# Attention logits computed once per query tile, with the probabilities transposed by DMA, in a hybrid decoder block

### Which function is being tuned?

```python
D_MODEL, BATCH, SEQ = 1024, 16, 2048          # D_FF 2816, all inputs float32
def reference(x, ...):
    h = rms_norm(x, norm_mix_pre_g)
    mq, mk, mv, dq, dk, dv, ga, gb = split(h @ w_in)
    # A: 8 block-sparse heads of 64: each query attends to its own block of 256 keys (causal)
    #    and to the 3 past blocks whose mean key has the largest dot product with it; ALiBi bias
    ya = moba_attention(mq, mk, mv, moba_slopes)
    # B: 4 heads, each with two causal maps: (softmax(q1 k1) - lam * softmax(q2 k2)) @ v, v 128 wide
    yb = diff_attention(dq1, dq2, dk1, dk2, dv, lam, diff_slopes)
    yb = rms_norm(yb, diff_subln_g, SUBLN_EPS) * 0.8
    merged = sigmoid(ga) * (ya @ w_branch_a) + sigmoid(gb) * (yb @ w_branch_b)
    x = x + rms_norm(merged @ w_out, norm_mix_post_g)
    h = rms_norm(x, norm_ffn_pre_g)
    f = (silu(h @ w_gate) * (h @ w_up)) @ w_down
    return x + rms_norm(f, norm_ffn_post_g)
```

### Which lines change?

The key-major product is gone. Each row (128 queries of one map) has its logits made once, query-major, in pieces of up to 1024 keys in two PSUM banks. VectorE drains a piece to an f32 row in SBUF, negated, and the same instruction gives the running minimum of the negated logits. ScalarE takes the exponential of the whole row from SBUF, with that minimum as bias. A DMA on SyncE's queue transposes the bf16 row, 128 columns at a time, and the result is the stationary operand of the weighted sum. The y tiles go the same way, by DMA. Bias rows move to GpSimd's queue. The accumulators of both maps of a tile now share one bank, the difference of the maps is scaled by ScalarE and combined by VectorE. The order of tiles alternates short and long rows, and the scheduler makes an order for each engine.

```diff
+NROWS = 256
+NPIECES = 384
+S_SLOTS = {"large": 2, "small": 3}
+PROB_SLOTS = {"large": 3, "small": 3}
+PT_SLOTS = {"large": 3, "small": 2}
+def tile_order(first, g):
+    if first and g == 0:
+        return list(range(16))
+    if g == 7:
+        return [qt for i in range(8) for qt in (15 - i, 7 - i)]
+    return [qt for i in range(8) for qt in (i, 8 + i)]
...
     # Schedule
+        self.orders = {eng: [] for eng in ("pe", "act", "dve", "pool", "sp")}
+    def rank(self, eng, kind, t, step, start):
+        if eng == "pe":
+            return {"s": 5, "p": 4, "gate": 6, "nt": 7, "proj": 3}[kind]
+        if eng == "dve":
+            return {"fr": 6, "fs": 5, "fifo": 7, "nd": 8, "hs": 0.5, "lam": 0.4, "d": 3}[kind]
...
     # TensorE
-    def scores(seq, what):
-            for j, (col, q0, nq) in enumerate(u.parts):
-                ins = e.matmul(ps[:, sb, col:col + nq], lhsT=kx[0:82, kt * 128:(kt + 1) * 128],
-                               rhs=q[0:82, u.c * 256 + q0:u.c * 256 + q0 + nq], start=True, stop=not u.last)
+    def logits(seq, pi):
+            for c0 in range(k0, k1, 512):
+                c1 = min(c0 + 512, k1)
+                bank = 2 * (pi % 2) + (c0 - k0) // 512
+                ins = e.matmul(ps[:, bank, 0:c1 - c0], lhsT=q[0:80, qt * 128:(qt + 1) * 128],
+                               rhs=kx[0:80, c0:c1], start=True, stop=not diagonal)
+                if c0 == k0 and gp >= 2:
+                    ins._wait_ge(s_drn, gp - 1)
...
+    def weighted_sum(seq, i):
+            for kt in range(r.qt + 1):
+                ins = e.matmul(acc[:, c0:c0 + w], lhsT=PT[r.cls][r.pt_slot][:, kt, :], rhs=VV[g % 2][:, kt, v0:v0 + w],
+                               start=(a == 0 and kt == 0), stop=(a == 1 and kt == r.qt), skip_group_check=True)
+                if kt == 0:
+                    ins._wait_ge(*row_transposed(seq, i))
...
     # VectorE
-                ins = e.tensor_reduce(out=pmax[a][:, qt, pc:pc + 1], in_=ps[:, bank, 0:nk], axis=AX.X, op=ALU.max)
+        def drain(seq, pi):
+            ins = e.tensor_scalar(out=dst[:, 1024 * pc:1024 * pc + w],
+                                  in0=ps[:, 2 * (pi % 2):2 * (pi % 2) + 2, :].rearrange("p b n -> p (b n)")[:, 0:w],
+                                  scalar1=-1.0, scalar2=None if pc == 0 else NM[:, r.i % 16, 0:1],
+                                  op0=ALU.mult, op1=ALU.min, accum_out=NM[:, r.i % 16, pc:pc + 1])
...
     # ScalarE
-                    ins = e.activation(out=PBF[us % NPB][:, 0:w], in_=ps[:, us % 3, 0:w], func=AF.Exp)
+            ins = e.activation(out=PROB[r.cls][r.prob_slot][:, 0:r.width], in_=SROW[r.cls][r.s_slot][:, 0:r.width],
+                               func=AF.Exp, scale=-1.0, bias=NM[:, r.i % 16, r.npieces - 1:r.npieces])
+        def scaled_maps(seq, tile):
+            for m in range(2):
+                ins = e.activation(out=dUT[n % 2][:, m, :], in_=acc[:, 129 * m + 1:129 * m + 129], func=AF.Copy,
+                                   scale=rl[tile % 4][:, m:m + 1])
...
     # SyncE
+        def transpose_row(seq, i):
+            if r.prev_pt is not None:
+                e.wait_ge(s_pv, NROWS * seq + r.prev_pt + 1)
+            e.wait_ge(s_exp, gr + 1)
+            e.dma_start(out=PT[r.cls][r.pt_slot][:, 0:n, :], in_=PROB[r.cls][r.prob_slot][:, 0:r.width],
+                        transpose=True).then_inc(s_ptr[gr % 8], 16)
+        def y_out(seq, g, b):
+            e.dma_start(out=out, in_=YG[g % 2][:, 4 * b:4 * b + 4, :].rearrange("p t d -> p (t d)"),
+                        transpose=True).then_inc(s_yT[g % 2], 16)
...
     # GpSimd, after its steps of the attention
+            e.wait_ge(s_mb, 32 * seq + 1)
             for hf in range(2):
                 e.dma_start(out=woT[...], in_=w_out_r[...]).then_inc(s_wo, 16)
-            gate_up_weights(0)
-            gate_up_weights(1)
             for j in range(2, 8):
                 e.wait_ge(s_mb, 32 * seq + 4 * (j - 2) + 4)
                 merge_weights(j)
+            e.wait_ge(s_mb, 32 * (seq + 1))
+            gate_up_weights(0)
+            gate_up_weights(1)
```

More of the change, by code:

```diff
@@ L100, in head_slot @@
     return 4 + g // 2 if is_diff(g) else g // 2
[L103 to L118, removed]
@@ new lines, with __init__, make_rows @@
+class Row:
+    def __init__(self, i, tile, g, qt, a, first_piece):
+        self.i, self.tile, self.g, self.qt, self.a = i, tile, g, qt, a
+        self.width = 128 * (qt + 1)
+        self.first_piece = first_piece
+        self.npieces = 1 if qt < 8 else 2
+        self.cls = "small" if qt < 8 else "large"
+        self.starts_group = False
+        self.new_chunk = False
+        self.new_mask = False
+def make_rows(first):
+    rows, pieces, qts = [], [], []
+    used = {"small": [], "large": []}
+    for g in range(8):
+        order = tile_order(first, g)
+        qts.append(order)
+        chunk, masks = -1, set()
+        for pos, qt in enumerate(order):
+            for a in range(2):
+                r = Row(len(rows), 16 * g + pos, g, qt, a, len(pieces))
+                r.starts_group = pos == 0 and a == 0
+                if qt // 4 > chunk:
+                    r.new_chunk, chunk = True, qt // 4
+                if not is_diff(g) and qt >= 8 and (a, qt // 4) not in masks:
+                    r.new_mask = True
+                    masks.add((a, qt // 4))
+                n, before = len(used[r.cls]), used[r.cls]
+                r.s_slot, r.prob_slot, r.pt_slot = (n % S_SLOTS[r.cls], n % PROB_SLOTS[r.cls], n % PT_SLOTS[r.cls])
+                r.prev_s = before[n - S_SLOTS[r.cls]] if n >= S_SLOTS[r.cls] else None
+                r.prev_prob = before[n - PROB_SLOTS[r.cls]] if n >= PROB_SLOTS[r.cls] else None
+                r.prev_pt = before[n - PT_SLOTS[r.cls]] if n >= PT_SLOTS[r.cls] else None
+                before.append(r.i)
+                rows.append(r)
+                pieces += [(r, pc) for pc in range(r.npieces)]
+    assert len(rows) == NROWS and len(pieces) == NPIECES
+    return rows, pieces, qts
@@ L139, in opens @@
 def opens(step):
-    return step[0] in SINGLE or (step[0] in PARTS and step[3] == 0)
+    return step[0] not in PARTS or step[3] == 0
 def closes(step):
-    return step[0] in SINGLE or (step[0] in PARTS and step[3] == PARTS[step[0]] - 1)
+    return step[0] not in PARTS or step[3] == PARTS[step[0]] - 1
 def proj(kind, g, c):
     return [(kind, g, c, p) for p in range(PARTS[kind])]
[L151 to L156, removed]
 def early_steps():
@@ L164, in early_steps @@
     for i, steps in enumerate(passes):
[L165 to L171, removed]
+        slots[2 * i + 2] += steps
     return slots
@@ L191, with y_ready @@
 class Schedule:
-    SEM, TO_PSUM = 0.10, 0.27
-    PLACES = {True: (0.317, 1.56, 0.012, 23.136, 39.177, -0.179, 30.398, 63.033, 36.0, 71.935, 6.738, 31.512, 36.597, 40.001),
-              False: (0.273, 1.341, 0.009, 26.821, 41.385, 3.672, 38.37, 56.447, 42.332, 66.575, 6.894, 22.702, 39.679, 12.361)}
+    SEM, TO_PSUM = 0.08, 0.25
+    SLACK = {"pe": 0.05, "dve": 0.05, "act": 0.05, "pool": 0.0, "sp": 0.0}
+    AGE = 4.0
+    QK_FROM, QK_TO, V_TO = 0.02, 0.62, 0.80
+    MASKS_AT = 0.70
     def __init__(self, first):
         self.first = first
[L201 to L208, removed]
+        self.rows, self.pieces, self.qts = make_rows(first)
+        self.orders = {eng: [] for eng in ("pe", "act", "dve", "pool", "sp")}
+        self.clock = {eng: 0.0 for eng in self.orders}
+        self.used = {eng: 0.0 for eng in self.orders}
+        self.dma = 0.0
+        self.table, self.count = {}, {"act": 0, "dve": 0}
+        self.done = {}
+        self.free, self.holder = {6: 0.0, 7: 0.0}, {6: None, 7: None}
+        self.progress = 0.0
+        self.fifo = {"act": [], "dve": []}
         if not first:
             self.take_early()
-            self.busy["act"], self.busy["dve"], self.free[5] = 2.0, 5.1, 3.5
-            done = self.done
-            done["acc", 0], done["acc", 1] = 0.0, 3.5
+            self.clock["dve"] = 1.5
+        self.make_queues()
+    def y_ready(self, g, b):
+        return max(pos for pos, qt in enumerate(self.qts[g]) if qt // 4 == b)
     def register(self, step, bank):
@@ L230, in take_early @@
         for step in EARLY:
[L231 to L241, removed]
+            if opens(step):
+                bank = 13 - bank
+                self.register(step, bank)
@@ L243, in needs @@
     def needs(self, step):
         kind = step[0]
[L245 to L254, removed]
+        if kind == "s":
+            pi = step[1]
+            r, pc = self.pieces[pi]
+            c = r.qt // 4
+            out = [("q", r.g, c), ("k", r.g, c), ("bias", r.g)] if pc == 0 else []
+            if pi >= 2:
+                out.append(("d", pi - 2))
+            if not is_diff(r.g) and c >= 2:
+                out.append(("gm", r.g, r.a, c))
+            return out
@@ new lines, in needs @@
+        if kind == "d":
+            pi = step[1]
+            r, pc = self.pieces[pi]
```

(222 more changed lines are left out.)

802 lines of the change are left out of this document (389 added, 413 removed).

### Where does the old version spend its time?

The page is one execution under the profiler, slowest core; times in us unless marked ns, Lnnn a source line. Parts: engine busy times, 40 slices in busy tenths (PEclk is TensorE's granted clock), DMA queues, the critical chain, the costliest instruction groups (busy, mean ns, idle before and its releaser), DMA issues.

```text
span 2676.8 us, 48904 instructions; the slowest of 8 cores (2653.4 to 2676.8 us)
## 1 busy us (share of the span) xinstructions
PE 2570.4 (96%) x19360; PEld 1484.9 (55%) x19360; DVE 1481.6 (55%) x2890; ACT 1394.4 (52%) x2894; POOL 280.3 (10%) x366
## 2 busy tenths in 40 slices
PE   5999999998999999999989999999999999999998
PEld 3567777775444444444446677777654444444444
DVE  5888888785336532233257888887733383122112
ACT  5567878786225653244217878787752283112111
POOL 1010101110110011011001111020201001100100
PEclk9899999998999999999999999999889999999999
DMA  7111010603343998377231111132214269844532
GB/s 171 13 26 18 10 22 10 69 6 57 35 37 126 219 145 109 103 118 106 48 77 29 26 18 18 18 51 29 33 32 40 24 206 159 118 100 96 73 46 101
DMA packets 228943, 183.47 MB, mean 69 GB/s; under 512 B 107818, under 2 KB 198444, under 8 KB 228716
## 3 DMA queue, kind: packets, MB, share of 16 engines
q0 software_dynamic: 199712, 87.05, 28.4%
q1 hardware_dynamic: 29004, 93.29, 11.0%
HBM read 233.52 MB, written 33.55 MB: 100 GB/s over the span
## 4 chain that ended last, share of the span: by engine, by line
PE 83%; DVE 7%; DMA 6%; issue 2%; ACT 2%; SPq 0%; POOL 0%; DVEq 0%; ACTq 0%; POOLq 0%
PE ps L1087 22%; PE ps L1102 11%; PE ps L1024 8%; PE ps L911 8%; PE ps L973 8%; PE ps L848 8%; PE ps L877 6%; PE ps L1041 4%; PE ps L922 4%; DVE pmax L1376 3%; DMA qk<-mrow 1%; DMA xin<-x 1%; DMA wsl<-w_in 1%; DMA wgu<-w_up 1%; PE ps L853 1%
## 5 line engine op out<-in xcount | busy, mean ns | idle before, releaser
L1376 DVE TENSOR_REDUCE pmax<-ps 128x1 f32<-128x512 f32 (+3 forms) x1280 | 725.3, 606 | 228.8 <-PE ps L973 121.4
L1197 ACT ACTIVATE pbf<-ps 128x512 bf16<-128x512 f32 (+1 forms) x1152 | 608.3, 579 | 206.8 <-PE ps L848 147.8
L1087 PE MATMUL ps<-reg,wgu 128*128 128x512 bf16 x2816 | 612.4, 379 | 2.7 <-DMA wgu<-w_up 2.7
L1087 PEld LDWEIGHTS ps<-reg,wgu 128*128 128x128 bf16 x2816 | 274.3, 98 | 329.9 <-issue 4.2
L848 PE MATMUL ps<-qk,qk 82*128 82x256 bf16 (+1 forms) x2304 | 436.2, 276 | 18.0 <-DMA qk<-mrow 18.0
L973 PE MATMUL ps<-qk,qk 80*128 80x512 bf16 (+3 forms) x1280 | 427.6, 358 | 13.4 <-DVE pmax L1376 7.0
L877 PE MATMUL ps<-vv,pbf 128*128 128x129 bf16 (+1 forms) x4352 | 376.2, 210 | 5.8 <-ACT pbf L1197 3.5
L877 PEld LDWEIGHTS ps<-vv,pbf 128*128 128x128 bf16 x4352 | 293.1, 100 | 115.2 <-ACT pbf L1197 26.8
L1522 DVE TENSOR_TENSOR actT<-ps,sg 128x512 bf16<-128x512 f32 x176 | 121.7, 692 | 411.3 <-PE ps L1087 395.4
L1102 PE MATMUL ps<-Wd,actT 128*128 128x512 bf16 x1408 | 309.3, 379 | 3.9 <-DVE actT L1522 3.9
L1261 ACT ACTIVATE sg<-ps 128x512 f32<-128x512 f32 x176 | 105.2, 597 | 373.7 <-PE ps L1087 373.5
(11 more groups left out here) (114 smaller groups left out, 2564.5 us busy)
## 6 DMA issues: line engine op xcount, KB each, us to landing
xin<-x SPq DMA_DIRECT2D x51, 512.0 KB, 5.0
wgu<-w_gate POOLq DMA_DIRECT2D x44, 512.0 KB, 8.3
wgu<-w_up POOLq DMA_DIRECT2D x44, 512.0 KB, 10.9
x1s<-tst SPq DMA_DIRECT2D x32, 512.0 KB, 3.2
xin<-x1s SPq DMA_DIRECT2D x32, 512.0 KB, 4.7
y<-tst SPq DMA_DIRECT2D x32, 512.0 KB, 2.9
wsl<-w_in POOLq DMA_DIRECT2D x48, 256.0 KB, 8.0
Wd<-w_down POOLq DMA_DIRECT2D x22, 512.0 KB, 12.6
```

Of the source, the lines that this page charges most:

```text
L1087: ins = e.matmul(ps[:, b0 + up, :], lhsT=wg[:, kc, w0:w0 + 128], rhs=h2T[:, kc, cs], start=(kc == 0), stop=(kc == 7))
L1197: ins = e.activation(out=PBF[us % NPB][:, 0:w], in_=ps[:, us % 3, 0:w], func=AF.Exp)
L1376: ins = e.tensor_reduce(out=pmax[a][:, qt, pc:pc + 1], in_=ps[:, bank, 0:nk], axis=AX.X, op=ALU.max)
```

### How long did it take before?

| | |
|---|---|
| runs of the kernel before | 2676.49, 2814.38, 3047.1 us |
| profiled execution: time of the run, span in the trace | 2676.49 us, 2676.8 us |
| spans of the 8 cores | 2653.4 to 2676.8 us |
| busy: TensorE, VectorE, ScalarE, GpSimd | 96%, 55%, 52%, 10% |
| gate matmuls of the merge (line 1024, both sequences): first and last start | 660.7 us, 2139.2 us |
| DMA, share of 16 engines: queue of GpSimd, queue of SyncE | 28.4%, 11.0% |

### What happened to the run time?

Run time went up by 3.1%.

The kernel became slower: 2755.5 to 2762.0 us in four runs, against 2676.5 and 2674.6 us before; the ratio is 1.031, with a 95% interval of 1.029 to 1.033. Runs in which the cores of one die, or of both, took some per cent longer at a lower granted clock are left out here and in all that follows, among them two of the kernel before with 2814 and 3047 us. The forecast was 2590 us, faster and not slower.

A forecast was written before the change was run, and what follows sets the result against it. The prediction took VectorE and ScalarE, both near 90% busy, to bound each attention stage at 530 to 550 us instead of 580; 2677 less 2 x 42 and 10 gave about 2590 us, range 2490 to 2770.

The forecast's parts named there:

- the sum: Whole kernel: 2677 less 2 x 42 for the attention stages and 10 for first feed-forward maxima, about 2590 us.
- the sentence on how it could come out slower: Attention stages: in-order DMA transposes at 2.7 us a row add 110 us a stage, near 2880 us; slower chance 0.28.
- VectorE's drains of the logits: Each attention stage: 768 drain instructions with 0.15 to 0.27 us fixed cost, 350 to 395 us against 363 before.
- For VectorE in all: Each attention stage: drains plus smaller finishing work bring VectorE to about 460 to 490 us.
- For ScalarE: Each attention stage: stays near 460 us, exponentials as wide in all, y copies gone, scaling of difference maps new.
- TensorE was to lose 280 us of busy time: Both attention stages: key-major product, triangles and y transposes removed, 140 us each; TensorE alone needs about 440 a stage.
- The allowance of a tenth for gaps between engines: Attention stages: two engines near 90%, waiting on each other, leave gaps of a tenth: 530 to 550 us a stage.

### Why was the prediction wrong: the DMA engines were not in the sum?

**Main cause.** The change moves the transposition of all probabilities to the DMA engines, and they can hardly do it in the time of a stage. With each row's transpose cut to one tile, and the weighted sums multiplying by the identity so that TensorE does not wait for it, the kernel took 2510 us; with the transposes as they are, 2759. So the transposes cost 250 us, more than the 166 us which the rest of the change gains on the kernel before (2676). With full transposes but no wait of TensorE it took 2678 us: 81 of the 250 us went with that wait, and the other 167 with the volume of the transposes, cut in this order. With the bytes cut in six of eight groups and the waits kept it took 2641.

**What a group costs the DMA engines.** A stage has 8 groups of 32 rows. The rows of a group, back to back in the kernel's order with nothing else running, took 54.5 us (109 for two). The four transposes of the y tiles take 6 us of SyncE's queue, as its timeline shows. The three weight loads take 7 us, as each load held up the transposes beside it by 2.3 us in a run with nothing else; by their share of a window of 300 us in which four groups' loads fall (13.8%, bias loads included) it is 10 us. That makes about 68 to 71 us, 540 to 570 for a stage.

With full transposes and no wait of TensorE the second stage took about 576 us, and SyncE's queue stood for 34 of them, waiting for probabilities. (The gate matmuls of that run start at 653.5 and 2126.0 us; what lies between the first merge's start and the second stage is 735 us as in the kernel after, and the last gate matmul starts 162 us after the first of its merge.) In the kernel after the queue stood for 93 of 631 us. What is left is 542 and 538 us: the same number from the other side. The stage before was 577 us. So the transposes alone nearly fill the time that TensorE needed with the second product: never kept waiting, they would save at most some 35 us a stage (an estimate, 577 less 542), and fed as they were without TensorE's wait, nothing. From SyncE's timeline of the kernel after, with the y transposes in their own rows:

```profile
1510.04 54.20 SPq L1737 DMA_TRANSPOSE probt<-prob  x25
1564.59 6.30 SPq L1747 DMA_TRANSPOSE reg<-yg  x4
1571.37 31.56 SPq L1737 DMA_TRANSPOSE probt<-prob  x12
```

Here the first 25 rows take 54.2 us, 2.2 us a row, one behind the other in one queue.

**The step that failed.** The sum took the time of a stage from TensorE, VectorE and ScalarE alone, 530 to 550 us, and had no term for the DMA engines. The transposes appeared only in the sentence on how it could come out slower, with 2.7 us for each of 256 rows and 2880 us in all, and were given a chance of 0.28. That mechanism was the right one, one queue in order that holds up TensorE, and its size was too large: without its own waits the queue took 2.1 us a row in the second stage (538 us for 256), with them 2.5, and 1.7 when full and alone (109 us for 64 rows). It should have been the main term. The numbers for it were not in the trace of the kernel before, which has no transposing DMA, and no row stood behind the 2.7 us, so more weight on slower was due.

**The rate of the transposes.** 211 GB/s were measured with 16 tiles in a transpose and nothing beside it, 164 in the kernel's mix, and 135 over the second stage, loads included. The Trainium skill, in "Advanced Engine Details and Errata", section "X-Bar Transpose (TRN2)", expects 350 to 400 GB/s for transposes, and the Trainium skill, in "DMA: Bandwidth & Descriptors", section "Latency and other measured facts", tells of one kernel with 261, for transposes with a non-contiguous middle dimension. By the 261, an estimate, a stage's 2176 tiles of 32 KB are 273 us, less than half of the 577 us that the stage took before. The measurements are lower, and they decide.

**What the wait adds.** Without TensorE's wait the kernel took 2678 us, and with it 81 us more. TensorE takes the steps in a fixed order, so a late row stops its next logits, then VectorE's drain, then ScalarE, and then SyncE has no probabilities to transpose (it stood for 93 us in the second stage, against 34 without TensorE's wait). The slow rows come where loads are issued: in the second stage the five longest stretches of transposes on the chain of waits, 10 to 17 us each, begin 3 to 11 us after the issue of weight loads. The chain and the timeline of the kernel after around one such place:

```profile
300.22 16.04 DMA probt<-prob
```

```profile
297.00 2.75 POOL L1625 DMA_DIRECT2D wsl<-w_in  x3 [4.48 <-PE ps L1040]
300.26 1.02 POOL L1645 DMA_DIRECT2D qk<-c_qx  x2 [0.52 <-issue]
301.26 0.96 POOL L1645 DMA_DIRECT2D qk<-c_kx  x2
```

The transposes issued beside three weight loads and four bias loads are on the chain for 16 us without a break. With seven eighths of the weight loads gone in six of eight groups, the kernel took about 70 us less (2683 to 2699 us).

**The clock.** TensorE's granted clock in the second stage was 0.84, against 0.96 in the same stage before (1400 to 1977 us) and 0.92 in the run at 2510 us. It was 0.50, the lower of the two levels (1.2 GHz), between 305 and 320 us, where TensorE waited 5.2 and 5.9 us for transposes:

```profile
core 5: us, PE busy (x) PEld busy (x) DVE busy (x) ACT busy (x) POOL busy (x), PEclk, DMA share, GB/s
300.00:305.00 5.00, 1.60 (x19) 1.11 (x19) 1.67 (x5) 4.42 (x10) 3.31 (x6) 0.90 1.18 124
305.00:310.00 5.00, 2.77 (x15) 1.67 (x16) 0.30 (x2) 0.00 (x0) 0.00 (x0) 0.50 1.57 113
```

The forecast had nothing on this. How much of the loss is the clock's and how much is that of the waits before it fell was not separated, nor whether the identity as an operand, in the two runs without TensorE's wait, changes the clock by itself.

**The other terms of the sum.** The forecast had 350 to 395 us a stage for VectorE's drains of the logits: 354 were measured. For VectorE in all it had 460 to 490: 471 in the first stage, 422 in the second. For ScalarE it had 460: 482 and 443. TensorE was to lose 280 us of busy time and need 440 us a stage: it lost 177 us, and 248 in the run at 2510 us; it was busy 479 us in the second stage at a clock of 0.84, and 439 in that run. The allowance of a tenth for gaps between engines was not too large: there ScalarE was busy 436 of the 499 us of the second stage, 87%, and VectorE 84%. The stage was still shorter than the 530 to 550 us of the forecast, as both had less to do than was forecast. So without the transposes the change was worth 166 us, not 87; the way in which its result was brought into the needed layout cost more.

### To carry to other kernels

A DMA that takes over work from an engine is a fifth engine with a load of its own: add up its time for each stage, with the price from a run of that very DMA in that very mix of sizes, before the gain on the other engines is counted. Here 68 to 71 us a group stood against the 72 that a group had taken before. When a resource so close to full feeds an engine that works in a fixed order, expect extra time from the waits on top (81 us here), and expect every other load on that resource to cost time: cutting the weight loads gave 6 us a group back.

### What did the runs show of the hardware?

- The price of a transpose from SBUF to SBUF depends on its length: 0.155 us for a tile of 128 x 128 bf16 with 16 tiles in one DMA, 0.174 with 8, and 1.26 us for a DMA of one tile, where an issue alone took SyncE's queue at least 1.08 us in the kernel with one tile in each. Short rows pay for the issue: 0.20 us a tile in the kernel's alternation of short and long.
- VectorE, ScalarE and TensorE at full load made no difference to the rate: 108 to 109 us for the same 64 transposes, against 109 alone.
- The median time from issue to landing was 3.7 us in the kernel and the longest 17.3 us. With one tile in each and no wait it was 2.2 and 11.5 us.
- The share of the 16 DMA engines does not tell how full the queue of transposes is: with the queue issuing without a break it was 1.14 with 16 tiles in a DMA, 0.86 in the kernel's mix and 0.13 with one tile.
